# Out and up projections as column pairs and quarters in unsplit float32, and squares on ScalarE, in an eight-core sparse-attention layer

## What was changed

The up projection takes its 64 own tokens as stationary columns of two products one behind the other, one for each side, to partitions 0 to 63 and 64 to 127 of a bank, and the halo tokens (32 columns, two of which are used) as four products to the four quarters of another bank: two input blocks x two sides. Its chunks are twice as wide (4 blocks of each side; five chunks and one of half the width). The out projection has the same form (two halves of 512 columns for the own tokens, four quarters of 256 for the halo), and its weights are no longer split: `SPLIT` ends at N_OUT, so eight `wh` and eight `wl` fall away, and the weight buffers are free when PE has used them. x, the squares and the result lie in halves over 128 partitions; where a root is needed, a small product with a constant (`halves`, `quarters`, made by DVE at the start) adds the halves up. DVE applies the gain after the out projection. In the MLP DVE adds the two partial sums of the halo (`conv_halo`). At the start ACT makes the squares and DVE adds them in three steps; PE sums them by six products with one moving column.

The core of the diff:

```diff
-SPLIT = [n for n in range(N_UP) if not N_W1 <= n < N_V]
+SPLIT = [n for n in range(N_OUT) if not N_W1 <= n < N_V]
-CHUNK = 2
-CHUNKS = FT // CHUNK
+CHUNK = 4
+CHUNK_BLOCKS = [CHUNK] * (FT // CHUNK) + [FT % CHUNK]
...
 POOL
-            for k in range(KT):
-                ...
-                g_.tensor_tensor(sq[:, min(k, 1), :], xT[:, k, :], xT[:, k, :], ALU.mult).then_inc(sq_done, 1)
-                if k:
-                    pool.wait_ge(sq_done, k + 1)
-                    g_.tensor_tensor(sq[:, 0, :], sq[:, 0, :], sq[:, 1, :], ALU.add).then_inc(sq_added, 1)
...
 ACT
                 a.activation(hT_h[:, k, :], xT[:, k, :], ACT.Identity, scale=...).then_inc(hT_h_done, 1)
+                if k == 5:
+                    high(1)
...
-            highs(1, 3)
+            for k in range(KT):
+                a.activation(sq[:, k, :], xT[:, k, :], ACT.Square).then_inc(sq_done, 1)
+                if k == 3:
+                    high(2)
...
-            highs(i_v + 3, i_out + 1)
+            high(i_v + 3)
...
 DVE
             lows(1, 2)
+            for step, n in enumerate((4, 2, 1)):
+                ...
+                v_.tensor_tensor(sq[:, 0:n, :], sq[:, 0:n, :], sq[:, n:2 * n, :], ALU.add).then_inc(sq_added, 1)
...
-            lows(i_v + 3, i_out, i_out + 1, i_out + 2)
-            window_units = range(UNITS, 2 * UNITS + 3)
-            for first, end in ((0, WITH_V3), (WITH_V3, len(window_units))):
-                ...
-                lows(i_out + 3 if first == 0 else i_out + 4)
+            lows(i_v + 3)
+            for n in range(UNITS, 2 * UNITS + 3):
+                if n % 2:
+                    pt_unit(dve, v_.tensor_copy, n, pt_dve)
...
+            v_.tensor_tensor(x1[:, :], sc[0][:, :], x1[:, :], ALU.add).then_inc(x1_done, 1)
+            v_.tensor_tensor(x1h[:, :], sc[1][:, 0:DQ], x1h[:, :], ALU.add).then_inc(x1_done, 1)
+            dve.wait_ge(hT2_ready, 1)
+            v_.tensor_tensor(hT2..., tr[0]..., mgain..., ALU.mult).then_inc(hT2_done, 1)
...
 PE, out projection
+            for j in range(KT):
+                n = N_OUT + j
+                wait_tile(pe, n)
+                ...
+                for h in range(2):
+                    t_.matmul(sc[0][OWN * h:OWN * h + OWN, :], oT[:, j, HALO:Q], w[:, DH * h:DH * h + DH], ...)
+                for q in range(4):
+                    m = t_.matmul(sc[1][HTOK * q:HTOK * q + HTOK, 0:DQ], oT[:, j, 0:HTOK], w[:, DQ * q:DQ * q + DQ], ...)
+                m.then_inc(whole, 1)
...
 PE, up projection
-                        m = t_.matmul(dst, hT2[:, k, :], slots[slot_of(n)[0]][:, CW * kk:CW * kk + CW], ...)
+                for k in range(KT):
+                    ...
+                    for z in range(SIDES):
+                        t_.matmul(bank[c % 2][OWN * z:OWN * z + OWN, 0:w], hT2[:, k, :], side(k, z), ...)
+                    if k % 2:
+                        ...
+                        for kk in (k - 1, k):
+                            for z in range(SIDES):
+                                r = HTOK * (SIDES * (kk % 2) + z)
+                                m = t_.matmul(bank[2 + c % 2][r:r + HTOK, 0:w], hT2h[:, kk, :], side(kk, z), ...)
+                            ...
+                                m.then_inc(whole, 1)
+                    if k == 3 and c:
+                        channels(c - 1)
```

More of the change, by code:

```diff
@@ L91, with chunk_tiles, up_tile, last_up_tile @@
 LATE = 2 * KT * T * 4 // (D * 4)
+def chunk_tiles(c):
+    return CHUNK_BLOCKS[c] * SIDES
+def up_tile(c, k):
+    w = CHUNK_BLOCKS[c] * P * SIDES
+    return N_UP + sum(CHUNK_BLOCKS[:c]) * SIDES + k * w // D, k * w % D
+def last_up_tile(c):
+    return up_tile(c, KT - 1)[0]
+def convs(c):
+    return SIDES * sum(CHUNK_BLOCKS[:c + 1])
 V_AGAIN, V_MGAIN = 0, KT
@@ L474, in _ @@
             scale(0)
-            for i in range(split_index(N_V), split_index(N_OUT)):
+            for i in range(split_index(N_V), len(SPLIT)):
                 low(i)
@@ L608, in _ @@
                     pt_unit(act, copy, n, pt_act)
-            high(i_out + 3)
             for t in range(TB):
@@ L675, in lows @@
                         make_low(dve, v_, i)
-            i_q, i_ks, i_kw, i_v, i_out = (split_index(n) for n in (N_Q, N_KS, N_KW, N_V, N_OUT))
+            i_q, i_ks, i_kw, i_v = (split_index(n) for n in (N_Q, N_KS, N_KW, N_V))
+            dve.wait_ge(const_ready, 3)
+            for z, w in ((halves, OWN), (quarters, HTOK)):
+                for r in range(0, P, w):
+                    v_.tensor_copy(z[r:r + w, :].rearrange("p (h t) -> p h t", t=w),
+                                   ident[r:r + w, r:r + w].unsqueeze(1).broadcast_to([w, P // w, w])).then_inc(rows_made, 1)
             lows(0)
@@ L1120, in channels @@
-                for m_ in range(2 * CHUNK):
-                    m = t_.transpose(bank[2 + c % 2][:, m_ * Q:(m_ + 1) * Q], u_tok[:, c % 2, m_ * P:(m_ + 1) * P], ident[0:Q, 0:Q])
+                pe.wait_ge(uh_copied, c + 1)
+                if c == 0:
+                    pe.wait_ge(hT2_done, 2)
+                else:
+                    pe.wait_ge(uT_done, c)
+                    pe.wait_ge(uhT_done, 2 * c)
+                for b in range(CHUNK_BLOCKS[c]):
+                    t_.transpose(tr[0][:, b * P:(b + 1) * P], u_tok[:, c % 2, b * P:(b + 1) * P], ident[:, :])
+                    m = t_.transpose(tr[1][:, b * P:(b + 1) * P], uh_tok[:, c % 2, b * P:(b + 1) * P], ident[:, :])
@@ L1148, in _ @@
                 m.then_inc(whole, 1)
+            pe.wait_ge(x2_squared, 1)
+            t_.matmul(sc[1][:, DQ + 2:DQ + 3], halves[:, :], sumsq[:, TB + 3:TB + 4], start=True, stop=True).then_inc(rows_ready, 1)
 def head_order():
@@ L1176, in positions @@
         tab[r, C_VALID + u] = tok - first >= CMP - 1
-    tab[0:Q, C_HALO] = np.concatenate([np.ones(OWN), np.arange(Q0, T - OWN) >= first])
+    tab[:, C_HALO] = Q0 + row % HTOK >= first
     head = hrow // HALO
@@ L1203, in weight_tiles @@
     tiles += list(w_out.reshape(HEADS, HD, D)[heads].reshape(KT, P, D))
-    for c in range(CHUNKS):
-        chunk = np.concatenate([w_up[:, :, FF * e + CHUNK * P * c:FF * e + CHUNK * P * (c + 1)] for e in range(2)], axis=2)
-        tiles += [chunk[2 * q:2 * q + 2].transpose(1, 0, 2) for q in range(CT)]
+    for c, n in enumerate(CHUNK_BLOCKS):
+        first, per = CHUNK * c * P, CHUNK // n
+        chunk = np.concatenate([w_up[:, :, FF * e + first:FF * e + first + n * P] for e in range(SIDES)], axis=2)
+        tiles += [chunk[i:i + per].transpose(1, 0, 2) for i in range(0, KT, per)]
     tiles += list(w_down.reshape(FT, P, D))
@@ L1241 @@
     res = run_bass_kernel_spmd(nc, in_maps, core_ids=list(range(CORES)))
-    return np.concatenate([r["out"] for r in res.results])[None]
+    return np.concatenate([r["out"].reshape(2, OWN, DH).transpose(1, 0, 2).reshape(OWN, D) for r in res.results])[None]
```

331 lines of the change are left out of this document (169 added, 162 removed).

## What the kernel has to compute

```python
x = x + nsa_mixer(rmsnorm(x, attn_norm), w_in, cmp_pos, cmp_w1, cmp_w2, w_out)
x = x + conv_glu_mlp(rmsnorm(x, mlp_norm), w_up, conv_w, conv_b, w_down)
return rmsnorm(x, final_norm)

def conv_glu_mlp(h, w_up, conv_w, conv_b, w_down):
    u = h @ w_up                                         # 1024 -> 2 x 2816
    u = causal width-3 depthwise convolution of u + conv_b
    a, g = split(u, 2)
    return (silu(g) * a) @ w_down                        # 2816 -> 1024
```

## Where the time went without the edit

| | |
|---|---|
| time, three runs | 285.02, 287.33, 306.09 us (median 287.33) |
| the profiled execution | 287.06 us; its slowest core, core 5, spans 285.3 us from the first to the last instruction |
| spans of the cores | 278.4 (core 2) to 285.3 us (core 5) |
| busy on core 5 | PE 255.6 us (90%), DVE 126.9, POOL 104.8, ACT 88.8 |
| DMA on core 5 | 57.77 MB, 203 GB/s over the span |
| costliest lines | up projection L1135: 77.4 us busy; fp32r projections L904 to L906: 81.1; down projection L1146: 19.3 |

### Profiler output for the unedited kernel

How to read it: one execution, slowest core, us unless ns; L and a number is a source line. 1 busy time by engine, 2 the same in 40 slices (tenths; PEclk the granted TensorE clock), 3 DMA queues, 4 the chain that set the end, 5 groups by cost and what they waited for, 6 DMA issues and landing times.

```text
span 285.3 us, 3079 instructions; the slowest of 8 cores (278.4 to 285.3 us)
## 1 busy us (share of the span) xinstructions
PE 255.6 (90%) x1101; PEld 141.5 (50%) x1101; DVE 126.9 (44%) x255; ACT 88.8 (31%) x176; POOL 104.8 (37%) x144
## 2 busy tenths in 40 slices
PE   0367998999999997999889999999999999999990
PEld 0235874688643996348668555333333333333320
DVE  0699949931532356647623134003333333335003
ACT  3573115493134132852206332411111111112002
POOL 2699833939823720445900300112222222222001
PEclk9997999999999999999979999999999999999997
DMA  6999934874000289120200499999999999989801
GB/s 159 313 341 346 303 106 123 276 261 117 1 0 0 88 289 292 70 74 0 76 0 0 158 294 319 327 382 319 316 302 297 293 287 322 319 284 297 310 2 37
DMA packets 16316, 57.77 MB, mean 203 GB/s; under 512 B 1835, under 2 KB 2347, under 8 KB 16301
## 3 DMA queue, kind: packets, MB, share of 16 engines
q1 hardware_dynamic: 15581, 56.38, 61.7%
q10 hardware_dynamic: 720, 1.20, 1.5%
HBM read 57.30 MB, written 0.26 MB: 202 GB/s over the span
## 4 chain that ended last, share of the span: by engine, by line
PE 82%; DVE 11%; DMA 3%; ACT 1%; POOL 1%; issue 1%; DVEq 0%; POOLq 0%; SPq 0%; ACTq 0%
PE bank L1135 26%; PE bank L1065 7%; PE bank L1146 7%; PE bank L973 6%; PE bank L1000 5%; PE bank L904 5%; DVE hT_l L682 4%; PE bank L905 4%; PE bank L906 4%; DMA xT_s<-xT 3%; PE bank L913 3%; PE bank L1086 3%; PE bank L915 3%; PE bank L914 3%; DVE wl L300 2%; PE bank L1016 2%
## 5 line engine op out<-in xcount | busy, mean ns | idle before, releaser
L1135 PE MATMUL bank<-slot,hT 128*66 128x512 f32 x176 | 77.4, 592 | 0.0
L1135 PEld LDWEIGHTS bank<-slot,hT 128*66 128x66 f32 x176 | 23.5, 138 | 44.9 <-issue 44.6
L904 PE MATMUL bank<-hT_h,wh 128*128 128x512 f32 x64 | 28.8, 450 | 15.4 <-DVE hT_l L682 14.1
L857 DVE SCALAR_TENSOR_TENSOR conv<-uT,vec,conv 128x64 f32<-128x64 f32 x88 | 21.1, 282 | 45.6 <-POOL conv L450 41.1
L300 DVE TENSOR_TENSOR wl<-slot,wh 128x1024 fp32r<-128x1024 f32 x21 | 34.9, 1679 | 14.1 <-ACT wh L508 14.0
L508 ACT ACTIVATE wh<-slot 128x1024 fp32r<-128x1024 f32 x28 | 29.3, 1056 | 36.4 <-PE bank L906 14.9
L450 POOL TENSOR_SCALAR conv<-uT,vec 128x64 f32<-128x64 f32 x44 | 18.2, 429 | 60.3 <-ACT uT L515 60.3
L300 POOL TENSOR_TENSOR wl<-slot,wh 128x1024 fp32r<-128x1024 f32 x7 | 17.7, 2533 | 25.1 <-ACT wh L508 25.1
L904 PEld LDWEIGHTS bank<-hT_h,wh 128*128 128x128 f32 x64 | 12.6, 197 | 27.5 <-issue 17.7
L905 PE MATMUL bank<-hT_h,wl 128*128 128x512 f32 x64 | 26.2, 410 | 0.0
L906 PE MATMUL bank<-hT_l,wh 128*128 128x512 f32 x64 | 26.1, 407 | 0.0
(11 more groups left out here) (152 smaller groups left out, 337.1 us busy)
## 6 DMA issues: line engine op xcount, KB each, us to landing
slot<-weights SPq DMA_DIRECT2D x102, 512.0 KB, 6.2
xT_s<-xT SPq DMA_DIRECT2D x4, 512.0 KB, 10.1
tab<-positions ACTq DMA_DIRECT2D x1, 673.5 KB, 9.0
x<-x_own SPq DMA_DIRECT2D x1, 264.0 KB
fgain<-final_gain SPq DMA_DIRECT2D x1, 256.0 KB, 7.7
out<-result SPq DMA_DIRECT2D x2, 128.0 KB, 2.3
wg<-w_gate ACTq DMA_DIRECT2D x1, 192.0 KB, 9.4
w2k<-w_k ACTq DMA_DIRECT2D x1, 128.0 KB, 10.7
```

The lines of the kernel that those rows point to most:

```text
L857: v_.scalar_tensor_tensor(conv[:, c % 2, m, :], uT[:, c % 2, m, tap:tap + OWN], gain(V_TAP + tap * 2 * FT + channel(c, m)), conv[:, c % 2, ...
L904: t_.matmul(dst[:, :], wh[:, s, c], hT_h[:, k, :], start=(k == 0), stop=False)
L1135: m = t_.matmul(dst, hT2[:, k, :], slots[slot_of(n)[0]][:, CW * kk:CW * kk + CW], start=(k == 0), stop=(k == KT - 1))
```

## Expected

From 180 us to the down projection's end PE alone was taken as the bound, weights not far behind. Terms: -8.3 + 1.4 + 0.8 + 0.3 - 4.2 - 5.5 - 0.7 = -16.2 from 287.06: 271 us, range 266 to 277.

## Measured

The kernel now needs 5.5% less time.

The changed kernel takes **271.19 us** (median of four; 287.28 for the kernel before, beside it), 0.9449 of the time before, with a 95% interval of 0.9364 to 0.9533. The execution with the trace took these 270.87 us; its slowest core is now core 7 with a span of 269.1. Against the 287.06 of the trace before that is -16.2 us, and the forecast was 271.

What follows compares the result with a forecast made beforehand.

Steps and rivals of the forecast that it cites:

- The pair and the set at 0.86: Up projection: two 64-column products, or four 32-column products, run at once and cost PE 0.86 us.
- a change at 0.15: PE: each switch between 64 and 32 stationary columns costs 0.15 us; 7.2 us for the up projection's 48.
- First rival, two at a time: Halo sets: only two quarters run at once, a set costs 1.72 us, total 293.2 us; chance 22%.
- Second rival, changes that cost nothing: Switches between 64 and 32 columns are free, 9.6 us go, but weights limit the total to 266; chance 12%.
- Its floor by the weights, 266: Weight transfers: starting at about 150 us and taking 106 us, they allow no total below 266 us.
- Third rival: Up and down projection: weights become the bound; at 285 GB/s tiles take 121.5 us, total 278.5; chance 11%.
- "I add nothing" for the weights: Weight transfers: 66 tiles take 106 us at 326 GB/s, PE has 114 until the last is used; no added time.
- The start, -5.5: Start: faster `hT_l` brings the second projection from 24.46 to 20.7 us (-3.8), and lost clock time goes; -5.5 us.
- The clock's -1.7: After the second projection's start: PE's stretch at a granted clock of 0.66 goes, saving 1.7 us.
- The value projection, -4.2: Value projection: without PE's wait for DVE's copies it takes core 2's 27.3 us, not core 5's 31.5; -4.2 us.
- The end: From DVE's addition to the DMA's issue: 4.25 us before, now fewer operations, each in one piece; -0.7 us.
- the out projection and the step: Out projection grows from 11.3 to 12.7 us, +1.4; the step behind it from 1.2 to about 2.0, +0.8.

Runs made afterwards that it cites:

- run 1: Changed kernel with the up projection's halo products on two quarters of the columns instead of four, order 0, 1, 0, 1: 289.63 us (profiled).
- run 2: Changed kernel with the up projection's halo products on two quarters instead of four, in program order 0, 0, 1, 1: 290.08 us (profiled).
- run 4: Changed kernel without the halo products of the up projection: 269.56 us.
- run 3: Changed kernel with all sixteen halo products of an up projection chunk after its eighth pair: 276.57 us (profiled).
- run 5: Changed kernel with sixteen halo products in one go and late weight buffers given back earlier, so tiles are fetched during the value projection: 277.96 us (profiled).
- run 6: Changed kernel with sixteen halo products in one go and 27 weight buffers instead of 17: 266.91 us.
- Run 8: Changed kernel with the second weight tile's high part behind the eighth hidden block on ScalarE, not ahead of the seventh: 269.28 us.
- run 7: Changed kernel with the squares and their sums on POOL again, instead of on ScalarE and DVE: 274.91 us (profiled).
- Runs 9 to 11: Changed kernel with three extra DVE operations in the value projection; then one waiting for ScalarE, plus one on POOL; then POOL's moved to meet it: 271.80, 271.67, 272.18 us.

## Afterwards

### Why the prediction was right, step by step

- **The pair and the set at 0.86, a change at 0.15.** Right: 1.87 for two pairs and a change, 1.00 for a set and a change, 0.12 to 0.14 for a change. The reason given for the set, that what lets two run is that they lie in different columns, is shown by runs 1 and 2. The up projection came out 0.5 us below its sum: the transposes between chunks take 5.1 us in all, not 5.8, the changes back 0.2 less than was taken, and against it stand 0.5 us of small products for the sums of squares, which had no term.
- **First rival, two at a time.** It fell, and run 2 with its reason. Its price was right: with two quarters a set takes 1.72 and a change, and the kernel 289.6, a little more than before.
- **Second rival, changes that cost nothing.** It fell too, by the same rows. Its floor by the weights, 266, was the right kind of number and 3.6 us too low (run 4: 269.6).
- **Third rival, and "I add nothing" for the weights.** The term of nothing held, since PE waits for no weight. But the margin behind it was mis-sized: 8 us were worked out (106 against 114), and the last tile lands only 1.5 to 2.4 us ahead of its use. The rate was nearly right (320 GB/s, 107.8 us); but the first packet came 2.7 us after SP's first issue at 149.0, which the 106 us leave out, and PE needed the last tile 112.9 us after that issue, not 114. The forecast's own floor of 266 had left 5 us, not 8. Where work is regrouped, one more thing decides that is not in a number of tiles by a rate: whether there are free buffers at every moment (runs 3, 5 and 6). The term's size was right by less than the text says.
- **The start, -5.5.** It brought 4.5, and the step that failed is the second projection's start: -3.8 was taken for it, and on core 7 it came out as -1.9. The sum had the second tile at 16.2; there it came at 17.3, ScalarE's new order held the last two blocks back behind it, PE stood for 2.52 us, and the six products that were left ran at the lower clock, 0.43 us apart instead of 0.23. Run 8 shows that this order is what cost it. The clock's -1.7 behind the second projection did come: from there to the first value product core 5 had taken 100.7 us, the five cores whose clock had not fallen there 99.1, and core 7 now takes 98.2. The 0.9 us that are left over had no term; they lie ahead of the query projection, where PE's wait of 1.10 us is gone, and it is luck that they make up for half of what was missing. That POOL and DVE hold each other up is shown by run 7.
- **The value projection, -4.2.** The size was right to 0.1 us for core 5, and PE's wait for DVE's copies is gone. The cause was only argued, and it lacked its condition. The prediction took core 2's time as that of a core whose clock did not fall; but core 2 had the same operations on DVE and lost nothing, because its waiting operation began ahead of POOL's. Runs 9 to 11 put operations back without POOL being first, and brought nothing back; the cores of the kernel before, beside each other, show the cause: 4.10 us behind POOL, 1.23 ahead of it. Of the 4.2 us about 2.5 are PE's wait (core 3) and the rest the clock.
- **The end.** -0.6 as counted, and -0.85 more behind it that was not: one transfer of the result instead of two ends sooner after its issue.
- **The sum** hit to 0.2 us because the start's 1.0 too much and 0.3 too little for the out projection and the step were made up for by the up projection (0.5) and the last transfer (0.85). Each term but the start is right to half a microsecond; the total is better than its parts, and that is luck.

### What to carry to other kernels

Price small products by the columns that they occupy, and put products that follow each other into different ones; a single set in a trace, or one run on fewer columns, gives the price. When the bound engine's stage gets shorter, run it once with that work left out: the floor that appears (here the weights, 1 to 2 us below) says how much of the next gain can arrive. And before work is regrouped, count how many buffers it holds and for how long: 4.3 us of saved PE time became 5.7 us of loss with 17 buffers, and came through in full with 27. When a wait is to be explained, look whether every core has it: the one core that lacks it can show the cause, as core 2 did here, before any run is made.

### What the runs showed of the hardware that was not expected

- A product in float32 overtakes one that stands ahead of it when its own columns are free: order 0, 0, 1, 1 took 1.85 us a set with its change, like 0, 1, 0, 1 with 1.84.
- DVE and POOL hold up whichever comes second: `hT_l` 1.45 us beside POOL's squares and 0.71 without them; POOL's operation 2.93 instead of 1.89 us when DVE's had begun 0.05 us ahead; and DVE's 4.10 instead of 1.23 us when POOL's had begun 6 to 28 ns ahead and POOL had a second one right behind it.
- With all eight cores fetching weights, a core gets 320 to 340 GB/s at a DMA share of about 1.00, whether PE keeps up (run 6) or waits (run 4).
